# A mixture-of-experts combine in two stacked parts times zeros and ones, with the experts seated by their counts

**Profile.** The page is one execution under the profiler, slowest core; times in us unless marked ns, Lnnn a source line. Parts: engine busy times, 40 slices in busy tenths (PEclk is TensorE's granted clock), DMA queues, the critical chain, the costliest instruction groups (busy, mean ns, idle before and its releaser), DMA issues. The chain is left out here.

```text
span 1920.7 us, 22784 instructions
## 1 busy us (share of the span) xinstructions
PE 1770.0 (92%) x8596; PEld 926.6 (48%) x8597; DVE 625.2 (33%) x1210; ACT 299.6 (16%) x518; POOL 125.1 (7%) x199
## 2 busy tenths in 40 slices
PE   6997897998888999689999999999999999999995
PEld 4775674876755676553333332233333333333333
DVE  2355231343440001744233333323343222333213
ACT  2224121120102000221011111111111101111001
POOL 0211210301300600100000000000000000000000
PEclk8898997998699999899999999999999999999998
DMA  9362118021147224149999999999999979899721
GB/s 322 113 217 88 44 39 312 2 98 44 40 135 258 99 102 174 44 171 424 390 377 426 425 425 426 425 424 426 425 426 425 400 277 370 301 420 395 262 88 40
DMA packets 115086, 494.58 MB, mean 257 GB/s; under 512 B 9947, under 2 KB 27548, under 8 KB 65831
## 3 DMA queue, kind: packets, MB, share of 16 engines
q1 hardware_dynamic: 113050, 491.21, 64.7%
q10 hardware_dynamic: 1984, 2.64, 0.5%
HBM read 487.39 MB, written 6.43 MB: 257 GB/s over the span
## 5 line engine op out<-in xcount | busy, mean ns | idle before, releaser
L1783 PE MATMUL ps_moe<-ext,xg 128*64 128x512 f32 x1280 | 287.5, 600 | 11.2 <-DMA ext<-in_w_gate 7.3
L1783 PE MATMUL ps_moe<-ring,xg 128*64 128x512 f32 x1280 | 284.1, 595 | 5.1 <-DMA ring<-in_w_up 5.1
L1783 PE MATMUL ps_moe<-ring,hT_moe 128*64 128x512 f32 x1280 | 282.0, 593 | 3.7 <-ACT hT_moe L1752 3.5
L763 PE MATMUL ps_mix<-hT,ring 128*128 128x320 f32 x896 | 264.6, 452 | 21.4 <-DVE ring L1235 10.6
L763 PEld LDWEIGHTS ps_mix<-hT,ring 128*128 128x128 f32 x896 | 175.8, 199 | 101.7 <-issue 17.0
L1783 PEld LDWEIGHTS ps_moe<-ring,hT_moe 128*64 128x64 f32 x1280 | 99.2, 137 | 165.9 <-issue 158.1
L1783 PEld LDWEIGHTS ps_moe<-ring,xg 128*64 128x64 f32 x1280 | 88.2, 137 | 187.0 <-issue 168.9
L1783 PEld LDWEIGHTS ps_moe<-ext,xg 128*64 128x64 f32 x1280 | 88.3, 138 | 184.6 <-issue 162.0
L1912 DVE TENSOR_SCALAR gate<-ps_moe 128x1024 f32<-128x1024 f32 x32 | 39.2, 1225 | 265.5 <-PE ps_moe L1763 265.5
L1921 DVE TENSOR_SCALAR hid<-ps_moe 128x256 f32<-128x256 f32 (+1 forms) x96 | 48.9, 509 | 217.3 <-PE ps_moe L1763 217.3
L1890 DVE TENSOR_TENSOR work<-work,ps_moe 128x640 f32<-128x640 f32 x128 | 99.7, 814 | 20.2 <-PE ps_moe L1798 19.8
(11 more groups left out here) (359 smaller groups left out, 1644.7 us busy)
## 6 DMA issues: line engine op xcount, KB each, us to landing
ext<-in_w_gate SPq DMA_DIRECT2D x128, 1024.0 KB, 13.8
ring<-in_w_up SPq DMA_DIRECT2D x128, 1024.0 KB, 14.2
ring<-in_w_down SPq DMA_DIRECT2D x128, 1024.0 KB, 12.3
ring<-in_w_in SPq DMA_DIRECT2D x18, 2048.0 KB, 8.3
ring<-in_w_ada SPq DMA_DIRECT2D x12, 2048.0 KB, 9.8
ext<-in_state_gdn_rec SPq DMA_DIRECT2D x8, 512.0 KB, 7.2
out_rec_sample<-ext SPq DMA_DIRECT2D x8, 512.0 KB, 6.1
ring<-in_w_branch_b SPq DMA_DIRECT2D x2, 2048.0 KB, 10.3
```

The lines of the kernel that those rows point to most:

```text
L763: last = nc.tensor.matmul(out, ring[:, place(i), k, P * j:P * j + P], rhs[:, k, :], start=k == 0, stop=k == NC - 1)
L1783: last = nc.tensor.matmul(ps[MID * a:MID * a + MID, bank + blk, :], lhs(blk, c), w[:, k, HALF * a:HALF * a + HALF], start=c == 0 and not ( ...
```

**Starting point.**

| what | value |
|---|---|
| median of 3 runs | 1922.13 us (1919.77 to 1923.59) |
| the profiled execution | 1922.41 us |
| its span | 1920.7 us |
| PE busy | 1770.0 us (92%) |
| DVE busy | 625.2 us (33%) |
| ACT busy | 299.6 us (16%) |
| HBM read | 487.39 MB, mean 257 GB/s over the span |
| combine matmuls (L1798) | 640 records, 103.3 us busy |

**Computes.**

```python
logits = xf @ w_router + b_router
top_val, top_idx = lax.top_k(logits, 4)
top_w = softmax(top_val)
...
gate = jnp.minimum(xb @ w_gate[e] + b_gate[e], 7.0)
up = jnp.clip(xb @ w_up[e] + b_up[e], -7.0, 7.0)
glu = gate * sigmoid(1.702 * gate)
rows = ((up + 1.0) * glu) @ w_down[e] + b_down[e]
...
y = zeros((N, D)).at[tok_sorted].add(rows * w_sorted[:, None])
```

**Change tried.** Two things. **The combine**: ACT first sums each slot's row of turned weights (`scale`, the one weight of that slot) while copying it, and copies the rows of the down product multiplied by it, rounded to fp32r, in four pieces of 64 partitions by 512; DVE makes put anew as zeros and ones, and subtracts the rounded part from the weighted rows into the other 64 partitions, in four pieces too (`split_rows`). The two parts stand stacked in 128 partitions, and `pair` multiplies them by put as fp32r, over 128 partitions at once, without splitting the array. `sig` is now the buffer of `hid`, which also takes the copied weights. **The seats**: DVE ranks the experts by count between the second and third block of the gather, a small matmul behind the gather spreads the result, and the loop visits the experts in the order of `turns`; count and first are in that order too. The number of the expert for its weights and its routes is read from `turns` on SP and DVE. Expert 0 keeps the first turn.

```diff
+    turns = sb("turns", [P, E], dt=I32)
...
+                for part, base in enumerate((0, 24, 16, 8)):
+                    bits = seat[:].rearrange("p (a b c d) -> p a b c d", a=2, b=2, c=2)[:, :, :, :, part]
+                    nc.gpsimd.iota(bits, pattern=[[-1, 2], [2, 2], [4, 2]], base=base + 1, channel_multiplier=0,
...
+                nc.gpsimd.memset(seat[:, 0:1], float(E - 1)).then_inc(pk, 1)
+                nc.gpsimd.memset(seat[:, 13:14], 1.0).then_inc(pk, 1)
...
+                pe.wait_ge(gath_s, 2 * NSPAN - 1)
+                pe.wait_ge(seat_s, SEAT0 + 1)
+                nc.tensor.matmul(ps[:, 0, SPAN:SPAN + 3 * E], ones[0:E, :], wt[0:E].rearrange("p a e -> p (a e)"),
+                                 start=True, stop=True).then_inc(rank_t, 1)
...
-                nc.vector.tensor_copy(count[:, 0:E], ps[:, 7, 3 * E:4 * E])
...
-                            nc.vector.tensor_scalar(first[:, b, :], begin[:], float(CAP * b), float(NPOS), ALU.add, ALU.min)
+                            nc.vector.tensor_scalar(first[:, b, E:E + 1], begin[:, E:E + 1], float(CAP * b), float(NPOS), ALU.add, ALU.min)
...
+                        key, ahead, at_seat = (sel[0:E, k, :] for k in range(3))
+                        dve.wait_ge(pk, 12)
+                        nc.vector.tensor_tensor(rank[0:E, 0, :], cnt[0:E, :], ident[0:E, 0:E], ALU.mult)
+                        nc.vector.tensor_tensor(rank[0:E, 1, :], begin[0:E, 0:E], ident[0:E, 0:E], ALU.mult)
+                        link(nc.vector.scalar_tensor_tensor(out=key, in0=cnt[0:E, :], scalar=float(E), in1=iota[0:E, 0:E],
+                                                            op0=ALU.mult, op1=ALU.subtract))
...
+                        link(nc.vector.memset(key[:, 0:1], -FAR))
+                        link(nc.vector.scalar_tensor_tensor(out=mine[:, 1:2], in0=mine[:, 0:1], scalar=float(E), in1=self_no[:],
+                                                            op0=ALU.mult, op1=ALU.subtract))
+                        link(nc.vector.memset(mine[0:1, 1:2], -FAR))
+                        link(nc.vector.tensor_scalar(ahead, key, mine[:, 1:2], None, ALU.is_gt))
+                        link(nc.vector.tensor_reduce(mine[:, 2:3], ahead, AX.X, ALU.add))
+                        link(nc.vector.tensor_scalar(at_seat, seat[:], mine[:, 2:3], None, ALU.is_equal))
+                        nc.vector.tensor_scalar(wt[0:E, 0, :], at_seat, mine[:, 0:1], None, ALU.mult)
+                        nc.vector.tensor_scalar(wt[0:E, 1, :], at_seat, mine[:, 3:4], None, ALU.mult)
+                        nc.vector.tensor_scalar(wt[0:E, 2, :], at_seat, self_no[:], None, ALU.mult).then_inc(seat_s, 1)
+                dve.wait_ge(rank_t, 2)
+                nc.vector.tensor_copy(count[:, 0:E], ps[:, 0, SPAN:SPAN + E])
+                nc.vector.tensor_copy(turns[:], ps[:, 0, SPAN + 2 * E:SPAN + 3 * E])
+                for b in range(PASSES):
+                    ins = nc.vector.tensor_scalar(first[:, b, 0:E], ps[:, 0, SPAN + E:SPAN + 2 * E], float(CAP * b), float(NPOS), ALU.add,
+                                                  ALU.min)
+                link(ins)
...
-            sig = sb("sig", [P, 2, HALF], st)
-            yrow = sb("yrow", [P, 2, HALF], st)
+            yrow = sb("yrow", [P, 2, D], st)
...
+            scale = sb("scale", [P, 2], st)
+            sig = hid
...
+            scale_s, low_s = sem("rt_left_s"), sem("rt_sel_s")
+            SCALE0, LOW0 = NTILE, 1
...
+            def expert_at(eng, e):
+
+                return e if isinstance(e, int) else eng.value_load(turns[0:1, bass.ds(e, 1)], min_val=0, max_val=E - 1)
...
+                    this = expert_at(sp, e)
                     for p in range(PIECES):
                         sp.wait_ge(piece_t, PIECES * (i - 1) + p + 1)
-                        load_piece(sp, e, p)
+                        load_piece(sp, this, p)
...
+                    act.wait_ge(put_t, i + 1)
+                    act.wait_ge(hid_s, 3 * i + 3)
+                    act.wait_ge(low_s, 4 * i + LOW0)
+                    for blk in range(2):
+                        nc.scalar.activation(sig[:, blk, 0:T], ps[:, 6 + blk, 0:T], ACT.Copy,
+                                             accum_out=scale[:, blk:blk + 1]).then_inc(scale_s, 1)
                     act.wait_ge(piece_t, PIECES * i + PIECES)
-                    nc.scalar.activation(yrow[:], ps[:, 4:6, :], ACT.Copy).then_inc(yrow_s, 1)
-                    act.wait_ge(put_t, i + 1)
-                    nc.scalar.activation(put[:], ps[:, 6:8, 0:T], ACT.Copy).then_inc(put_s, 1)
+                    for blk in range(2):
+                        act.wait_ge(scale_s, 2 * i + blk + 1 + SCALE0)
+                        for a in range(2):
+                            nc.scalar.activation(r(yrow[own(a), blk, cols(a)]), ps[own(a), 4 + blk, :], ACT.Copy,
+                                                 scale=scale[own(a), blk:blk + 1]).then_inc(yrow_s, 1)
...
                     for blk in range(blocks):
                         for a in range(2):
-                            last = nc.tensor.matmul(ps[:, bank + a, 0:T], yrow[MID * a:MID * a + MID, blk, P * j:P * j + P],
-                                                    put[MID * a:MID * a + MID, blk, :], start=blk == 0, stop=blk == blocks - 1)
+                            last = nc.tensor.matmul(ps[:, bank + a, 0:T], r(yrow[:, blk, HALF * a + P * j:HALF * a + P * j + P]),
+                                                    r(put[:, blk, :]), start=blk == 0, stop=blk == blocks - 1)
                     last.then_inc(comb_t, 1)
 
                 def first_pairs(i, blocks):
-                    pe.wait_ge(yrow_s, i + 1)
                     pe.wait_ge(put_s, i + 1)
+                    pe.wait_ge(low_s, 4 * i + 4 + LOW0)
                     pair(i, 0, 4, blocks)
                     pair(i, 1, 6, blocks)
 
...
+                def split_rows(i):
+
+                    dve.wait_ge(scale_s, 2 * i + 2 + SCALE0)
+                    nc.vector.tensor_scalar(r(put[:]), sig[:, :, 0:T], 0.0, None, ALU.not_equal).then_inc(put_s, 1)
+                    for blk in range(2):
+                        for a in range(2):
+                            dve.wait_ge(yrow_s, 4 * i + 2 * blk + a + 1)
+                            nc.vector.scalar_tensor_tensor(out=r(yrow[own(1 - a), blk, cols(a)]), in0=ps[own(a), 4 + blk, :],
+                                                           scalar=scale[own(a), blk:blk + 1], in1=yrow[own(a), blk, cols(a)],
+                                                           op0=ALU.mult, op1=ALU.subtract).then_inc(low_s, 1)
+
...
+                    this = expert_at(dve, e)
                     if not start:
                         dve.wait_ge(piece_t, PIECES * i)
...
+                    if not first_of_pass:
+                        split_rows(i - 1)
...
+                        if n == 0:
+                            dve.wait_ge(glu_s, i + 1)
                         nc.vector.tensor_scalar(hid[:, blk, part], ps[:, 2 + blk, part], LIMIT, -LIMIT, ALU.min,
                                                 ALU.max).then_inc(clip_s, 1)
-                        if n == 0:
-                            dve.wait_ge(glu_s, i + 1)
...
                 def epilogue(b):
+                    split_rows(b * E + E - 1)
                     for j in range(4):
```

More of the change, by code:

```diff
@@ L1477, in experts @@
             cmax = sb("cmax", [P, 1], st)
+            seat = sb("seat", [E, E], st)
+            self_no = sb("self_no", [E, 1], st)
+            mine = sb("mine", [E, 4], st)
             ld, h_s, hr_t, hr_s, lg_t, lrow_s, arg_s, exp_s, sel_s, rank_t, pk, row_s, left_s, spot_s, gath_t, gath_s, hm_s = (
@@ L1481, in experts @@
             sq_s, sum_t, mean_s, log_s, rs_s = norm
+            seat_s, SEAT0 = exp_s, 1
             block = st.enter_context(nc.Block())
@@ L1670, in _ @@
                         link(ins)
+                        key, ahead, at_seat = (sel[0:E, k, :] for k in range(3))
[4 more added lines that the diff above has]
+                                                            op0=ALU.mult, op1=ALU.subtract))
+                        nc.vector.tensor_reduce(mine[:, 0:1], rank[0:E, 0, :], AX.X, ALU.add)
+                        nc.vector.tensor_reduce(mine[:, 3:4], rank[0:E, 1, :], AX.X, ALU.add)
+                        link(nc.vector.memset(key[:, 0:1], -FAR))
[15 more added lines that the diff above has]
+                link(ins)
         with ExitStack() as st:
@@ L1689, in experts, with own, cols @@
             slots_s = sem("rt_pk")
+            scale_s, low_s = sem("rt_left_s"), sem("rt_sel_s")
+            SCALE0, LOW0 = NTILE, 1
+            def own(a):
+                return slice(MID * a, MID * a + MID)
+            def cols(a):
+                return slice(HALF * a, HALF * a + HALF)
+            def expert_at(eng, e):
```

(12 more changed lines are left out.)

4 lines of the change are left out of this document (added).

**Effect.** New time over old: 0.9821, so faster.

| | before | after |
|---|---|---|
| median | 1920.95 us (1917.70 to 1923.59) | 1884.93 us (1884.82 to 1888.49) |
| ratio | | 0.9821, 95% interval 0.9804 to 0.9837 |
| profiled execution | 1922.41 us (span 1920.7) | 1884.82 us (span 1883.1) |
| PE, DVE, ACT busy | 1770.0, 625.2, 299.6 us | 1730.8, 739.3, 362.0 us |

The median of before is now of four executions. The forecast was 1885.2 us, so the total came out as forecast. Not all of its parts did, and that is the more useful reading. I cut both profiled executions at the same four places: the start of ACT's copy of 128x2048, which opens the gather; PE's first gate product; the start of PE's last turning of weights; the end of DVE's last addition to yacc.

A forecast was written before the change was run, and what follows sets the result against it. PE was taken to bound the experts nearly everywhere, the weights' DMA one run of N. From 1922.4 us, seats -16.1, combine -25.0, added work +2.5 and end +1.4 sum to -37.2, giving 1885.2 us; range 1875 to 1900.

The forecast's parts named there:

- The seats, -16.1: Order of the 32 experts: spacing W removes weight-DMA waits (-19.7), changed kinds of turns cost +3.6; together -16.1 us.
- W: Expert with more than 64 rows (two blocks); its turn behind an N was forecast at 48.79 us.
- rival 4: Expert order: the seats don't spread the W as the formula says, so order brings nothing; 1901 us, chance 0.04.
- rival 3: Expert loop: DMA still binds in some groups because SP asks later, half of 19.7 stays; 1895 us, chance 0.07.
- N: Expert with at most 64 rows (one block); its turn was forecast to go from 25.80 to 25.32 us.
- The combine, -25.0: PE's fp32r pairs over 128 rows in the experts: first groups 18.6 and second groups 6.4 us saved, -25.0.
- first group: Two pairs on PE between gate and up products, on the path; forecast 0.80 (N) or 1.40 us (W).
- second group: Two pairs on PE behind the up product; shortening brings nothing except 0.91 us in an N behind a W.
- rival 1: PE's pairs: full weight loads come out of hiding, 0.35 us per matmul; 1927 us, chance 0.04.
- rival 2: ACT and DVE chain from down product to first group is late for PE (2.6 us spare forecast); 1897, chance 0.11.
- The gather, +2.5: Seat computing on DVE between the gather's second and third blocks +2.4, matmul and copies behind it +0.1 us.
- The end, +1.4: Behind the expert loop: chain 5.1, a pair 0.5, four additions of 0.82 make 8.9 against 7.55 us, +1.4.

**Why the prediction was right and wrong.**

**The seats, -16.1: right.** In the kernel with the seats alone the experts take 1035.82 where before has 1050.11: -14.3, and -16.0 without the one fall of the clock. The lead that carried the argument (at least 16.4 by the earlier trace rows, "some 20" at the start) is 21.4. The W sit where the formula has them (rival 4: no). Nothing was lost by reading the number of the expert on SP and DVE: there is no wait for a DMA (rival 3: no), and with the seats alone an N takes 25.81 where before has 25.80. That the order matters by the spacing of the W, and not by itself, is shown by the W put first.

**The combine, -25.0: right in mechanism, nearly in size.** Without the clock's falls the stage goes from -16.0 with the seats to -41.8 with both, so -25.8. The parts: first group 0.78 and 1.37 against 0.80 and 1.40, N 25.30 against 25.32, N behind a W 26.47 against 26.56, W 48.79 as told. The 0.20 fixed per group, read from the earlier trace rows, holds (0.19). That the second group brings nothing in N and W, and 0.91 in an N behind a W, holds too (3.43 to 2.52).

**Weight loads (rival 1): no.** The 320 loads of the pairs take 191 ns each while their matmuls start 147 ns apart, as the gather had shown:

```profile
L1865 PE MATMUL ps_moe<-put,yrow 128*128 128x320 f32 x320 | 65.0, 334 | 5.4 <-DVE yrow L1959 4.8 <-DVE work L1968 0.6
L1865 PEld LDWEIGHTS ps_moe<-put,yrow 128*128 128x128 f32 x320 | 48.0, 191 | 41.3 <-issue 40.3 <-DVE work L1968 1.0
```

The Trainium skill, "TensorE: Matmul & The Clock Gate", section "The mechanism", has a line by which loads overlap only where the row group differs; these rows do not bear it out either.

**The chain (rival 2): in time.** 2.3 us spare against 2.6, and the doubled subtractions show where it begins to cost.

**The gather, +2.5: right** (+2.8), and that all of it is on PE's path is shown by moving it. **The end, +1.4: short by 0.7.** PE waits 4.82 there for yrow, its clock then is 0.50, and the pairs' matmuls start 0.27 apart in place of 0.15. From the start of the first pair to DVE's first addition it is 0.91 (0.5 forecast); the rest is mostly the chain, which is 0.3 longer than forecast:

```profile
1853.00:1859.30 6.30, 2.84 (x8) 2.07 (x8) 4.86 (x7) 0.79 (x2) 0.00 (x0) 0.50 0.00 1
```

```profile
1854.97 1.94 PE L1865 MATMUL ps_moe<-put,yrow 128*128 128x320 f32 x6 [4.82 <-DVE yrow L1959]
```

**The step that failed** is the first one: "TensorE's granted clock in the stretch shown is 1.00 (2.4 GHz), so one duration per operation will do". It was read off before, where no expert's turn fell, and carried over to a kernel in which PE pauses more. The second group was rightly said to bring no time, but the 0.5 us taken from it became idle time of PE in front of an idle time that was there already, and in three of eight W turns the clock answered: +5.4. Filling the pauses takes these 5.4 away. The Trainium skill, "TensorE: Matmul & The Clock Gate", section "A second HAM failure mode: psum-queue depth-cycling", names this kind of thing, short idle times between groups of matmuls that send the clock back and forth; these runs agree, with pauses of 0.82 us at the longest.

**What stays open** is which turns fall. The W turns of all these kernels (without the repeat), sorted by the pauses for hid that their traces show:

| pauses in the W turn | where | turns | fell |
|---|---|---|---|
| 0.20, 0.29, 0.82 | W behind an N: changed kernel, combine alone, subtractions doubled, first group doubled, W first | 28 | 17 |
| 0.18, 0.82 | W behind a W of the same five; W behind an N with the second group doubled | 19 | 3 |
| 0.82 | W behind an N: before, seats alone; all with the first two pauses filled | 21 | 3 |
| no 0.82 | all with the three filled and with the combine in f32; W behind a W: before, seats alone, second group doubled | 36 | 0 |

No turn fell without the 0.82, and no N turn fell in any of these kernels, though most N turns of the changed kernel have the 0.20 and a second pause of 0.28. With the two short pauses ahead of the 0.82 more turns fall. The first row is 3 of 7, 3 of 6 and 3 of 7 turns in the first three kernels, 7 of 7 with the first group doubled and 1 of 1 with the W first; the choice of turns was the same in both profiled executions of the changed kernel and differs between kernels, and no run tells why. The turns of one execution may hang together, so these counts are no chances.

**The total** hit to 0.3 us by luck: -6.2 of an untouched stretch stood against +5.4 of the clock and +1.1 of gather, end and last block, with the turns otherwise 0.7 shorter than forecast. By its own parts the forecast was 5.8 us too fast, 0.3% of the time; without the luck it would have been some 1891, still between the 1875 and 1900 that were given.

**What to carry to other kernels.**

When work is removed that lies beside other work, ask what its engine does instead: here 0.5 us more of PE's idle time, in front of 0.8 that was there, cost up to 2.8 us in the next product, and matmuls that nobody reads were cheaper. Two bounds that take turns (DMA in some turns, PE in others) make edits worth more together than apart, so price each edit in the schedule that the other one leaves. Compare stretches cut at the same instructions before believing that a total confirms a sum.

**What the runs showed of the hardware that I had not expected.**

The granted clock can fall to 0.50 after three pauses of 0.20, 0.29 and 0.82 us, although PE is busy for 50.05 of the turn's 51.57 us, and it fell at the same turns in both profiled executions of the changed kernel; without the 0.82 it fell in none of 36 W turns. Eight matmuls of 0.15 us in these pauses cost nothing and keep it at 1.00. Of DVE's subtractions of 64x512 with an operand in PSUM, 0.75 long, the second of a doubled one starts 0.67 behind the first, so a row's length overstates one right behind another; from piece to piece in the changed kernel it is 0.77 to 0.79.
